# First feed-forward opened on scaled x: the shift row applied afterwards, as a bias

### What is the reference?

```python
hh = _rms(x, g_norm[0]) * (1 + mo(1)) + mo(0)      # scale row mo(1), shift row mo(0), from silu(c) @ w_ada + b_ada
x = x + 0.5 * mo(2) * _rms(_swiglu(hh, w_ffn1_in, w_ffn1_out), g_norm[1])

def _swiglu(h, w1, w2):
    a, b = jnp.split(h @ w1, 2, axis=-1)
    return (jax.nn.silu(a) * b) @ w2
```

### Which lines change?

The steps `scaled`, `raw`, `shiftcol`, `shift`, `shifted`, `bias` and `early` take the place of part of `col`, `mod` and `hid`. Before the first piece only the four scale slabs are used. `hT` is multiplied by the scale (`scaled`), and `j` 0 to 3 of tiles 0 and 1 are multiplied from it (`raw`). Five of these eight results are copied from PSUM to fp32 buffers, three stay in their banks. The four shift slabs are used after `raw(2, 1)`, and the shift column is added to `hT` in place (`shifted`). TensorE multiplies the shift column by the `w1` slabs of `j` 0 to 3 and turns the result into per-partition columns (`bias`), which ScalarE and VectorE add when they make silu and product (`early`). Everything from `j` 4 on, and tile 2, reads the shifted `hT` as before. The loads of x wait for other slabs, and the step `ada(2)` stands later. A slab's place in the ring follows the new order of use.

```diff
     on("T", 0, 3)
-    on("mod", 0, 0, 0)
-    on("mod", 0, 0, 1)
+    on("scaled", 0, 0)
+    on("scaled", 0, 1)
     on("col", 2)
-    on("mod", 0, 0, 2)
+    on("scaled", 0, 2)
     on("col", 3)
-    on("mod", 0, 0, 3)
-    for c in range(4, 6):
+    on("scaled", 0, 3)
+    for c in (4, 5):
         on("sq", 0, c)
         on("pre", 0, c)
-    for i, (j, t) in enumerate([(j, 0) for j in range(4)] + [(j, 1) for j in range(4)] + [(j, t) for j in range(4, 6) for t in range(2)]):
-        if i == 3:
-            for q in range(4):
-                on("mod", 0, 1, q)
-        on("hid", 0, j, t)
-        if i < 4:
-            on("T", 0, i + 4)
-        if i < 2:
-            on("sq", 0, i + 6)
-            on("pre", 0, i + 6)
-        if 5 <= i < 9:
-            on("sq", 0, i + 3)
-            on("pre", 0, i + 3)
-        if 6 <= i < 10:
-            on("T", 0, i + 2)
-        if i == 10:
-            for q in range(4):
-                on("mod", 0, 2, q)
-            on("tab")
+        on("raw", c - 4, 0)
+    on("T", 0, 4)
+    on("raw", 2, 0)
+    on("sq", 0, 6)
+    on("pre", 0, 6)
+    on("T", 0, 5)
+    on("raw", 3, 0)
+    on("sq", 0, 7)
+    on("pre", 0, 7)
+    on("T", 0, 6)
+    on("T", 0, 7)
+    for q in range(4):
+        on("scaled", 1, q)
+    for j in range(3):
+        on("raw", j, 1)
+    for q in range(4):
+        on("shiftcol", q)
+    on("raw", 3, 1)
+    on("shift")
+    on("shifted", 0)
+    on("bias")
+    on("sq", 0, 8)
+    on("pre", 0, 8)
+    on("shifted", 1)
+    on("early", 1, 1)
+    on("hid", 0, 4, 0)
+    on("T", 0, 8)
+    on("early", 2, 1)
+    on("early", 3, 1)
+    on("sq", 0, 9)
+    on("pre", 0, 9)
+    on("hid", 0, 4, 1)
+    on("T", 0, 9)
+    on("early", 0, 0)
+    on("early", 1, 0)
+    on("sq", 0, 10)
+    on("pre", 0, 10)
+    on("hid", 0, 5, 0)
+    on("T", 0, 10)
+    on("early", 2, 0)
+    on("sq", 0, 11)
+    on("pre", 0, 11)
+    on("early", 3, 0)
+    on("hid", 0, 5, 1)
+    on("T", 0, 11)
+    for q in range(4):
+        on("mod", 0, 2, q)
+    on("early", 0, 1)
+    on("tab")
...
-        if j == 1:
-            on("ada", 2)
...
+        if n == 3:
+            on("ada", 2)
...
+        raw_ = {(0, 0): RA, (1, 0): RB, (2, 0): SS[0], (3, 0): SS[1], (0, 1): RG}
...
+            def column(b, before, r, q, name):
+                nm = ("ada", r, q)
+                w = W(nm)
+                for half in range(2):
+                    o_ = 8 * half + 2 * q
+                    for k in range(8):
+                        for x in m.need("pe", *before, ("w", nm), ("cT32",)):
+                            pe.wait_ge(*x)
+                        mm(ps[:, b, o_:o_ + 2], w[:, k * 256 + half * 128:k * 256 + half * 128 + 128], cT32[:, k, 0:2], k == 0, k == 7, *([slots.free(nm), name] if half and k == 7 else []))
+
+            def shiftcol(q):
+                b, before = banks.give(6, 1, ("shift_ps",), ("shift",))
+                column(b, before if q == 0 else (), 0, q, ("shift_ps", q))
+
+            def bias_():
+                b, before = banks.give(7, 1, ("bias_ps",), ("bias_rows",))
+                for k in range(8):
+                    for j in range(4):
+                        for x in m.need("pe", *before, ("sh32",)):
+                            pe.wait_ge(*x)
+                        mm(ps[32 * j:32 * j + 32, b, 0:256], sh32[:, k, :], W(("w1", 0, j))[:, k * 256:(k + 1) * 256], k == 0, k == 7, *([("bias_ps",)] if (j, k) == (3, 7) else []))
+                b, before = banks.give(6, 1, ("biast_ps",), ("bias",))
+                for half in range(2):
+                    for w in m.need("pe", *before, ("bias_rows",), ("ld_mcol",)):
+                        pe.wait_ge(*w)
+                    mm(ps[:, b, 8 * half:8 * half + 8], stage_(0)[:, 128 * half:128 * half + 128], sel, True, True, *([("biast_ps",)] if half else []))
+
+            def raw(j, t):
+                rhs = lambda k: hT[:, k, t * 512:(t + 1) * 512]
+                ready = lambda k: [("scaled", t, k)]
+                a, b = ("a_ps", 0, j, t), ("b_ps", 0, j, t)
+                kept = (j, t) in raw_
+                at0 = 2 * (j % 3)
+                at, before = banks.give(at0, 1, a, ("rawa", j, t) if kept else ("silu", 0, j, t))
+                feat(a, at, before, ("w1", 0, j), 0, rhs, ready, False)
+                at, before = banks.give(at0 + 1, 1, b, ("rawb", j, t) if kept else ("hid", 0, j, t))
+                feat(b, at, before, ("w1", 0, j), 128, rhs, ready, False)
...
+            def raw(j, t):
+                if (j, t) in raw_:
+                    for w in m.need("act", ("a_ps", 0, j, t)):
+                        a.wait_ge(*w)
+                    a.activation(out=raw_[j, t][:, 0:512], in_=ps[:, banks_raw(j), :], func=AF.Copy).then_inc(*m.up("act_tile", ("rawa", j, t)))
...
+            def early(j, t):
+                i, before = tring.take(("gate", 0, j, t), ("hid", 0, j, t))
+                for w in m.need("act", ("a_ps", 0, j, t), ("bias",), *before):
+                    a.wait_ge(*w)
+                src = raw_[j, t][:, 0:512] if (j, t) in raw_ else ps[:, banks_raw(j), :]
+                a.activation(out=tmp3[:, i, :], in_=src, func=AF.Silu, bias=bias[:, 2 * j:2 * j + 1]).then_inc(*m.up("act_tile", ("silu", 0, j, t)))
...
+            def scaled(g, q):
+                gs = slice(512 * g, 512 * g + 512)
+                for k in (2 * q, 2 * q + 1):
+                    o_ = 8 * (k % 2) + 2 * q
+                    for w in m.need("dve", ("hT", 0, 4 * g + 3), ("modc", 0, q)):
+                        v.wait_ge(*w)
+                    v.tensor_scalar(out=hT[:, k, gs], in0=hT[:, k, gs], scalar1=modv[:, 0, 0, o_:o_ + 1], scalar2=0.0, op0=ALU.mult, op1=ALU.add).then_inc(*m.up("dve_tile", ("scaled", g, k)))
+
+            def raw(j, t):
+                if (j, t) in raw_:
+                    for w in m.need("dve", ("b_ps", 0, j, t)):
+                        v.wait_ge(*w)
+                    v.tensor_copy(out=raw_[j, t][:, 512:1024], in_=ps[:, banks_raw(j) + 1, :]).then_inc(*m.up("dve_tile", ("rawb", j, t)))
+
+            def shift():
+                for w in m.need("dve", *[("shift_ps", q) for q in range(4)], ("ld_mcol",)):
+                    v.wait_ge(*w)
+                v.tensor_tensor(out=modv[:, 0, 1], in0=ps[:, 6, 0:16], in1=bmod[:, 0], op=ALU.add).then_inc(*m.up("dve_tile", ("shift",)))
+                for w in m.need("dve", ("shift",)):
+                    v.wait_ge(*w)
+                for h in range(2):
+                    out = sh32[:, h::2, :].rearrange("p q (r s) -> p q r s", s=2)
+                    src = modv[:, 0, 1, 8 * h:8 * h + 8].rearrange("p (q s) -> p q s", s=2)
+                    ins = v.tensor_copy(out=out, in_=src.unsqueeze(2).to_broadcast([128, 4, 16, 2]))
+                ins.then_inc(*m.up("dve_tile", ("sh32",)))
+
+            def shifted(g):
+                gs = slice(512 * g, 512 * g + 512)
+                for k in range(8):
+                    o_ = 8 * (k % 2) + 2 * (k // 2)
+                    for w in m.need("dve", ("shift",), ("b_ps", 0, 3, g)):
+                        v.wait_ge(*w)
+                    v.tensor_scalar(out=hT[:, k, gs], in0=hT[:, k, gs], scalar1=modv[:, 0, 1, o_:o_ + 1], scalar2=0.0, op0=ALU.add, op1=ALU.add).then_inc(*m.up("dve_tile", ("hm", 0, g, k)))
+
+            def bias_():
+                for w in m.need("dve", ("bias_ps",)):
+                    v.wait_ge(*w)
+                v.tensor_copy(out=stage_(0), in_=ps[:, 7, 0:256]).then_inc(*m.up("dve_tile", ("bias_rows",)))
+                for w in m.need("dve", ("biast_ps",)):
+                    v.wait_ge(*w)
+                v.tensor_copy(out=bias, in_=ps[:, 6, 0:16]).then_inc(*m.up("dve_tile", ("bias",)))
+
+            def early(j, t):
+                i = tring.at(("gate", 0, j, t))
+                src = raw_[j, t][:, 512:1024] if (j, t) in raw_ else ps[:, banks_raw(j) + 1, :]
+                for w in m.need("dve", ("b_ps", 0, j, t), ("silu", 0, j, t), ("bias",), *([("rawb", j, t)] if (j, t) in raw_ else [])):
+                    v.wait_ge(*w)
+                v.scalar_tensor_tensor(out=hidden[:, j, t * 512:(t + 1) * 512], in0=src, scalar=bias[:, 8 + 2 * j:9 + 2 * j], in1=tmp3[:, i, :], op0=ALU.add, op1=ALU.mult).then_inc(*m.up("dve_tile", ("hid", 0, j, t)))
...
-                for w in m.need("sp", ("w", ("ada", 0, 2))):
+                for w in m.need("sp", ("w", ("w1", 0, 0))):
                     s.wait_ge(*w)
                 for i in range(4, 8):
                     load_xst(i)
                 s.dma_start(out=lgt, in_=rows_d[:, R_LG:R_LG + 8].partition_broadcast(128)).then_inc(*m.up("ld_lgt", ("ld_lgt",), step=16))
-                for w in m.need("sp", ("w", ("w1", 0, 2))):
+                for w in m.need("sp", ("w", ("ada", 0, 2))):
```

More of the change, by code:

```diff
@@ L469, in build_program @@
         hidden = U[:, 0:33792].rearrange("p (j t) -> p j t", t=NTOK)
+        sh32 = U[:, 9216:9472].rearrange("p (k n) -> p k n", n=32)
+        bias = U[:, 9472:9504].bitcast(F32)
```

(38 more changed lines are left out.)

### What did one profiled run look like?

How to read it: one execution, slowest core, us unless ns; L and a number is a source line. 1 busy time by engine, 2 the same in 40 slices (tenths; PEclk the granted TensorE clock), 3 DMA queues, 4 the chain that set the end, 5 groups by cost and what they waited for, 6 DMA issues and landing times.

```text
span 1191.6 us, 19659 instructions; the slowest of 8 cores (1189.3 to 1191.6 us)
## 1 busy us (share of the span) xinstructions
PE 1129.8 (95%) x6482; PEld 582.1 (49%) x6482; DVE 717.5 (60%) x1302; ACT 480.4 (40%) x890; POOL 318.8 (27%) x469
## 2 busy tenths in 40 slices
PE   1599999999999989999999999999999999999996
PEld 1344566654444545545444444554444466664442
DVE  0237777762343889868555476656235467776864
ACT  1444544441322537842233264472124245451222
POOL 3211344321113024422323242322112224330122
PEclk9999999999999999999999999999999999999999
DMA  9997966844339872439997579699998848443342
GB/s 174 193 217 99 150 96 106 157 69 115 106 107 183 214 130 67 78 65 139 180 169 114 91 204 195 120 146 159 169 174 166 129 67 126 59 66 89 107 142 88
DMA packets 44018, 155.73 MB, mean 131 GB/s; under 512 B 5624, under 2 KB 5904, under 8 KB 43920
## 3 DMA queue, kind: packets, MB, share of 16 engines
q0 software_dynamic: 27312, 97.66, 53.4%
q1 hardware_dynamic: 14880, 50.53, 14.5%
q10 hardware_dynamic: 1728, 6.29, 1.4%
HBM read 226.93 MB, written 25.19 MB: 212 GB/s over the span
## 4 chain that ended last, share of the span: by engine, by line
PE 85%; DMA 4%; DVE 4%; ACT 2%; issue 2%; POOL 1%; DVEq 0%; ACTq 0%; SPq 0%; POOLq 0%
PE ps L668 84%; DMA sb_W<-w_all 2%; DMA sb_U<-x_in 2%; PE ps L767 1%; ACT sb_U L1232 0%; DVE sb_Sa L1667 0%; ACT sb_xn L1251 0%; DVE sb_hT L1430 0%; PE ps L946 0%; ACT sb_U L1261 0%; PE ps L982 0%; DVE sb_W L1477 0%; DVE sb_U L1720 0%; DVE sb_Sb L1667 0%; POOL sb_W L1845 0%
## 5 line engine op out<-in xcount | busy, mean ns | idle before, releaser
L668 PE MATMUL ps<-sb_hT,sb_W 128*128 128x512 bf16 (+1 forms) x1828 | 382.3, 360 | 5.4 <-DMA sb_W<-w_all 5.1
L668 PEld LDWEIGHTS ps<-sb_hT,sb_W 128*128 128x128 bf16 x1828 | 177.0, 98 | 177.3 <-issue 15.0
L668 PE MATMUL ps<-sb_W,sb_U 128*128 128x512 bf16 x918 | 202.9, 379 | 0.2 <-DVE sb_t L1439 0.2
L668 PE MATMUL ps<-sb_W,sb_hT 128*128 128x512 bf16 x768 | 171.1, 379 | 1.0 <-DVE sb_U L1453 0.7
L1845 POOL DMA_DIRECT2D sb_W<-w_all x186 | 103.5, 562 | 256.2 <-PE ps L668 238.1
L668 PEld LDWEIGHTS ps<-sb_W,sb_U 128*128 128x128 bf16 x918 | 89.3, 98 | 105.5 <-issue 0.4
L668 PEld LDWEIGHTS ps<-sb_W,sb_hT 128*128 128x128 bf16 x768 | 74.0, 98 | 86.2 <-issue 2.6
L668 PE MATMUL ps<-sb_U,sb_W 128*128 128x512 bf16 (+1 forms) x532 | 116.1, 367 | 0.0
L1853 POOL TENSOR_SCALAR sb_ssq<-sb_ssq 128x1 f32<-128x1 f32 x72 | 22.8, 317 | 283.9 <-ACT sb_junk L1141 111.6
L1904 POOL TENSOR_TENSOR sb_W<-sb_W 128x512 bf16<-128x512 bf16 x30 | 41.3, 1375 | 162.5 <-DVE sb_xn L1587 81.9
L668 PEld LDWEIGHTS ps<-sb_U,sb_W 128*128 128x128 bf16 x532 | 52.0, 98 | 56.6
(11 more groups left out here) (269 smaller groups left out, 1602.6 us busy)
## 6 DMA issues: line engine op xcount, KB each, us to landing
sb_W<-w_all POOLq DMA_DIRECT2D x186, 512.0 KB, 12.5
xs<-sb_xb SPq DMA_DIRECT2D x24, 512.0 KB, 4.1
sb_xb<-xs SPq DMA_DIRECT2D x24, 512.0 KB, 5.5
sb_U<-x_in SPq DMA_DIRECT2D x12, 512.0 KB, 18.9
sb_xb<-x_in SPq DMA_DIRECT2D x12, 512.0 KB, 5.8
y_out<-sb_xb SPq DMA_DIRECT2D x11, 512.0 KB, 3.9
st_out<-sb_Sb ACTq DMA_DIRECT2D x6, 512.0 KB, 10.1
st_out<-sb_Sa ACTq DMA_DIRECT2D x5, 512.0 KB, 7.9
```

The costliest lines, as they stand in the source:

```text
L668: ins = pe.matmul(out, lhsT=lhsT, rhs=rhs, start=start, stop=stop, skip_group_check=again)
```

### How fast was the old version?

| | |
|---|---|
| time, median of 3 (lowest, highest) | 1192.26 us (1191.94, 1192.79) |
| the profiled execution: its time, its span | 1193.46 us, 1191.6 us |
| busy share of the span: PE, DVE, ACT, POOL | 95%, 60%, 40%, 27% |
| chain that ended last: PE, DMA, DVE, ACT | 85%, 4%, 4%, 2% |
| slices of 29.8 us, the first four: PE busy, tenths | 1, 5, 9, 9 |
| the same: DMA busy, tenths | 9, 9, 9, 7 |
| granted TensorE clock in all 40 slices, tenths | 9 |

### What happened to the run time?

Slower: a run takes 1.3% more time than it did.

The changed kernel took 1207.38 us (median of 4; 1206.68 to 1208.76) beside 1192.28 us (1191.94 to 1192.79) for the kernel before on the same chip: ratio 1.0127, 95% interval 1.0114 to 1.014, some 15 us slower. Executions in which the cores of one die showed a lower granted clock and the time was longer by 2% or more are left out of all times here.

What follows compares the result with a forecast made beforehand. TensorE (95% busy) was taken to bound the kernel, except for the load-bound opening. Terms: -3.2 + 2.0 + 1.1 + 0.9 + 0.6 = +1.4 us, giving 1193.6 us, range 1190.3 to 1196.8 us.

Steps and rivals of the forecast that it cites:

- no change: Whole kernel: time within 0.2% of the kernel before, chance 0.45; faster 0.24, slower 0.31.
- The opening: Before tile 1: first piece some 8 us sooner, but loads of x let tile 1 open only about 3.2 us sooner.
- The price of the shift row: On TensorE: shift columns 2.0 us, bias product about 1.06 us, idle for its way through VectorE and back about 0.9 us.
- The cold start: First matmuls of tile 1, after the new wait: 16 take 5.09 us cold against 3.62 us; 0.6 us counted.
- The extra copies and adds fit into idle time: Added copies and adds of the change: claimed to fit into idle time, with no term in the sum.
- The strongest way to a slower time: Between 60 and 95 us: VectorE's added work holds up pieces of `j` 4 and 5 by 2 to 3 us: 1196.5 us.

Runs made afterwards that it cites:

- a reordered version of the changed kernel: Changed kernel with the old stage order for chunks 8 to 11, tile 2's scaling and `tab`, plus the last three delayed silus ahead of `tab`: 1198.22 us.
- the three best kernels: Changed kernel with old stage order, 1198.08 us; that with last delayed silus ahead of `tab`, 1198.22; changed kernel with longer chunk lead and shifted PSUM ring, 1198.28.

### Why was the prediction wrong?

I predicted 1193.6 us (1190.3 to 1196.8) and "no change"; measured were 1207.38 us, 15.1 us more than the kernel before. The main cause is an order of steps that made a chain through four engines longer than the work that covers it; putting back the old distance of these steps alone gave 6.7 of the 15.1 us. The steps, one by one:

**The opening: right.** TensorE was to open its first piece at about 36 us instead of 44.66 and opened at 35.88. The claim that this buys little, because the loads of chunks 4 to 7 of x hold tile 1, was right: tile 1 opened 3.8 us sooner on core 7 (3.2 forecast), 4.3 us in the mean of the eight cores. In a reordered version of the changed kernel these loads were issued one weight slab later, with nothing else changed: tile 1 opened 2.9 us later on core 1 and the kernel took 1201.7 instead of 1198.2 us.

**The price of the shift row: right but for one size.** The shift columns took 1.6 us on TensorE (2.0 forecast); the bias product, its way through VectorE and back, 2.3 us from 77.68 to 79.98 us (2.0 forecast). The cold start was mis-sized: I counted 0.6 us. Up to the end of the third piece of tile 1 TensorE needed 12.3 us instead of 11.1 us before, 1.2 us more. The granted clock of core 7 was 0.50 from 58 to 62 us, after 0.49 us of work in the four before; before the change it was 1.00. The Trainium skill's page "TensorE: Matmul & The Clock Gate" (section "What's actually happening") has two levels, 1.2 and 2.4 GHz, the lower one after idleness; 0.50 in these rows is the lower one. Balance at the first piece that is made the old way: +1.3 us, against +1.4 us forecast. That these agree so closely is luck: 0.6 us more gain in the opening and 0.6 us more cost of the cold start cancel, and so nearly do the shift columns and the bias.

**"The extra copies and adds fit into idle time", and all behind tile 1 is unchanged: this step failed.** I added up busy time and looked at no order. Between the first piece of `j` 4 and tile 2 the kernel lost another 7.6 us on core 7, and waits of TensorE make up 6.95 us of it.

The main cause is the lead of the chunk chain: how long before its transpose a chunk is started. A chunk of tile 2 is squared on ScalarE, rooted on GpSimd, scaled on VectorE and transposed on TensorE. The kernel before squares a chunk before the chunk ahead of it is transposed. The change squares it afterwards, behind the copy of that transpose and behind one or two delayed silus in ScalarE's queue. The loop from one transpose to the next then takes 6.0 us where two silus stand in it, a piece and a transpose 3.9 us, and TensorE waits 1.96, 2.02 and 1.41 us for chunks 9, 10 and 11. With nothing but these squares and scalings put back one piece earlier the kernel took 1200.7 us instead of 1207.4: 6.7 us of the 15.1. With only the delayed silus moved out of the loop it took 1204.5 us: they are part of the length, not all of it, as waits of 2.1 us at these transposes stayed. The diff shows the place of these steps in plain lines; I read it and priced only what was new.

Three smaller causes stand beside it:

- Chunk 11, the scaling of tile 2 and the step `tab` (small tables for the mixer) now come straight ahead of tile 2: TensorE waited 1.56 us there, and on core 7 the first piece of tile 2 took 5.84 instead of 3.62 us, with a granted clock of 0.50 from 106 to 108 us; on six other cores it took 4.0 to 4.4 us. With the old order for all of the stage the kernel took 1198.1 us, 9.3 us below the changed one.
- The ring of PSUM banks came out differently. Before, the last direct piece of tile 2 lies in banks 1 and 2, and after the change in 7 and 0; the first reduced product reuses bank 0 at once. TensorE waited 2.6 us for it on six cores and 1.1 to 1.2 us on two. With the ring pushed on by two banks, on top of the restored lead, the kernel took 1198.3 instead of 1200.7 us, though waits of 1.6 us for a silu and 0.5 us for GpSimd came in its place.
- The slowest core sets the time, and the cores lie further apart. In the four executions of the changed kernel the slowest was 2.4 to 4.3 us above the mean of the eight, another core each time; in 19 of the kernel before it was 0.7 to 2.2 us above. That is some 2 us of the 15.1; the mean core lost the other 13 us, from 1189.0 to 1202.1 us. In the profiled one core 2 opened tile 1 at 62.56 us, the others by 60.25 us, and ran at a granted clock of 0.57 from 130 to 134 us, after its wait for bank 0.

The strongest way to a slower time that I named was VectorE, holding up the pieces of `j` 4 and 5 by 2 to 3 us with its adds and products. The place was right and the size and the mechanism were not: it was order in ScalarE's queue, and three times the size.

Not settled: the three best kernels stayed 5.6 to 6.0 us over the kernel before. This rest is in every core and not in a wider spread: with the old order for all of the stage the mean core was 1194.7 us over four executions, against 1189.0 us before, and the slowest was 1.0 to 1.9 us above it. In that kernel's trace tile 2 opened 2.5 us late in the mean of the eight cores (97.0 against 94.5 us), of which some 1.3 us is the balance of the opening and 0.5 us a longer wait in the bias; behind it came waits of 1.8 us for a silu behind `tab` and of 1.7 us for bank 0. Lead, order and bank were not put right in one kernel together, so no run shows whether the change could break even.

### What carries over to other kernels?

When a diff moves steps that pass through several in-order queues, walk one turn of the loop from an engine's instruction to its next one and compare it with the work that covers it. Busy shares of 30 to 60% say nothing about it: here it was 6.0 us against 3.9. If the steps are moved, keep their distance in pieces, and look where a ring of buffers lands afterwards, since a changed number of `take` calls can put a product on the bank that is emptied last. And time gained ahead of a load that still has to land becomes idle time, with a slow clock behind it.

### What did the runs show of the hardware that was not expected?

- A long wait can cost more than itself. With the lead restored, a wait of 2.6 us was followed on every core by slow matmuls: on core 3 the next eight took 2.54 us and the four behind them 1.46 us, at a granted clock of 0.72 and 0.50 in the two stretches of 2 us. In the changed kernel the same wait was followed by 1.46 and 0.81 us on core 1, and by slow matmuls on cores 2 and 5. Why one fell and the other didn't is open.
- Such a fall also moves the yardstick. In the profiled execution of the kernel before, TensorE waited 0.69 and 1.25 us just before 812 us on core 7; the granted clock from 812 to 816 us was 0.57 and eight matmuls took 2.95 us. Core 1 had waits of 0.69 and 1.24 us and kept 1.00, and its eight took 1.89 us. Five of the eight cores fell there, and their last part, from the first reduced product on, is 1.5 to 1.9 us longer than that of the others. So spans of one profiled execution are no measure for a microsecond.
- The granted clock in the profile does not show all slow matmuls. In the kernel before 16 matmuls took 5.09 us from 44.66 us on, where 16 take 3.62 us later, and the profile gives a granted clock of 1.00 for 44 to 46 and 46 to 48 us. Up to 47.6 us they start 0.43 us apart and from 47.9 us on 0.22 us, so the first ones ran at half the pace. The trace holds no record of the clock before 47.7 us, and the view prints 1.00 for such a stretch. The first 32 of the changed kernel took 9.28 us with 1.00 from 36 to 46 us, and there the first record is at 40.3 us. Durations are the safer reading.
